# Weight and input blocks as contiguous 512 KB slabs in HBM, in an encoder layer with two attention branches

## What was changed

Each transfer of weights, and each pair of 128-row blocks of `xT`, now reads one contiguous piece of HBM of 128 x 1024 float32 (512 KB). Before, its 128 rows of 4 KB lay 16 KB apart (`xT`, `wg`, `wpa`, `wpb`) or 32 KB apart (`ws`, `wo`). The host packs accordingly. What lands in the tiles, the issuing queue and the order of issue stay. Loads of `xT` that take four or eight row blocks read rows of 8 or 16 KB before and read two or four slabs of 4 KB rows after.

```diff
-    d_xT = nc.dram_tensor("xT", [4, 128, 4096], F32, kind="ExternalInput").ap()
+    d_xT = nc.dram_tensor("xT", [4, 4, 128, 1024], F32, kind="ExternalInput").ap()
-    d_ws = nc.dram_tensor("ws", [128, 8192], F32, kind="ExternalInput").ap()
-    d_wg = nc.dram_tensor("wg", [7, 128, 4096], F32, kind="ExternalInput").ap()
-    d_wpa = nc.dram_tensor("wpa", [128, 4096], F32, kind="ExternalInput").ap()
-    d_wpb = nc.dram_tensor("wpb", [128, 4096], F32, kind="ExternalInput").ap()
-    d_wo = nc.dram_tensor("wo", [128, 8192], F32, kind="ExternalInput").ap()
+    d_ws = nc.dram_tensor("ws", [8, 128, 1024], F32, kind="ExternalInput").ap()
+    d_wg = nc.dram_tensor("wg", [7, 4, 128, 1024], F32, kind="ExternalInput").ap()
+    d_wpa = nc.dram_tensor("wpa", [4, 128, 1024], F32, kind="ExternalInput").ap()
+    d_wpb = nc.dram_tensor("wpb", [4, 128, 1024], F32, kind="ExternalInput").ap()
+    d_wo = nc.dram_tensor("wo", [8, 128, 1024], F32, kind="ExternalInput").ap()
...
         def load_ws(kc, after=()):
-            dma("pool", WS[:, kc, :], d_ws[:, kc * 1024:(kc + 1) * 1024], [RG_SZ] + list(after), [("WS", kc)])
+            dma("pool", WS[:, kc, :], d_ws[kc], [RG_SZ] + list(after), [("WS", kc)])
 
         def load_xt(n, k0, k1, after=()):
-            dma("pool", XT[:, n, k0:k1, :], d_xT[n, :, k0 * 512:k1 * 512].rearrange("p (k t) -> p k t", t=512),
+            dma("pool", XT[:, n, k0:k1, :].rearrange("p (j k) t -> p j (k t)", k=2),
+                d_xT[n, k0 // 2:k1 // 2].rearrange("j p c -> p j c"),
                 list(after), [("XT", n, k) for k in range(k0, k1)])
 
         def wg_piece(g, slot, f):
             dma("pool", WROT[:, slot, f, :, :],
-                d_wg[g, :, f * 1024:(f + 1) * 1024].rearrange("p (k c) -> p k c", c=128), [], [("W", slot, f)])
+                d_wg[g, f].rearrange("p (k c) -> p k c", c=128), [], [("W", slot, f)])
...
-                        "pool", w_[:, q, :], d_[:, q * 1024:(q + 1) * 1024], [RG_W], [(k_, q)]))(w_, d_, k_, q))
+                        "pool", w_[:, q, :], d_[q], [RG_W], [(k_, q)]))(w_, d_, k_, q))
...
+def _slabs(m):
+    return np.ascontiguousarray(m.reshape(128, -1, 1024).transpose(1, 0, 2))
```

More of the change, by code:

```diff
@@ L1059 @@
     QA_, KA_, VA_, ZA_, QB_, KB_, VB_, ZB_, GA_, GB_ = 0, 512, 640, 768, 1280, 1792, 1920, 2048, 2560, 3584
-    ws = _pack(w, _pair_idx(QB_) + _cols(KB_, 128) + _cols(VA_, 128) + _cols(VB_, 128) + _cols(KA_, 128))
+    ws = _slabs(_pack(w, _pair_idx(QB_) + _cols(KB_, 128) + _cols(VA_, 128) + _cols(VB_, 128) + _cols(KA_, 128)))
     groups = [_pair_idx(QA_), _pair_idx(ZB_), _pair_idx(ZA_)]
@@ L1063 @@
         groups.append(_cols(GA_ + 256 * g, 256) + _cols(GB_ + 256 * g, 256))
-    wg = np.stack([np.concatenate([_pack(w, g[128 * f:128 * f + 128]) for f in range(4)], axis=1) for g in groups], axis=0)
+    wg = np.stack([np.stack([_pack(w, g[128 * f:128 * f + 128]) for f in range(4)], axis=0) for g in groups], axis=0)
     rows = np.array(_pair_idx(0), dtype=np.int64)
     every = _cols(0, DM)
-    wpa = _pack(np.asarray(w_proj_a, np.float32)[0][rows], every)
-    wpb = _pack(np.asarray(w_proj_b, np.float32)[0][rows], every)
-    wo = _pack(np.asarray(w_out, np.float32)[0], every)
+    wpa = _slabs(_pack(np.asarray(w_proj_a, np.float32)[0][rows], every))
+    wpb = _slabs(_pack(np.asarray(w_proj_b, np.float32)[0][rows], every))
+    wo = _slabs(_pack(np.asarray(w_out, np.float32)[0], every))
     cvec = np.zeros((128, 20), np.float32)
@@ L1088 @@
         m = dict(shared)
-        m["xT"] = np.ascontiguousarray(x[b].T.reshape(8, 128, 4, 512).transpose(2, 1, 0, 3).reshape(4, 128, 4096))
+        m["xT"] = np.ascontiguousarray(x[b].T.reshape(4, 2, 128, 4, 512).transpose(3, 0, 2, 1, 4).reshape(4, 4, 128, 1024))
         m["x"] = np.ascontiguousarray(x[b])
```

## The program it belongs to

```python
def hybrid_layer(x, w_in, ...):          # x: 8 x 2048 x 1024, float32
    h = x @ w_in
    qa, ka, va, za, qb, kb, vb, zb, ga, gb = jnp.split(h, IN_OFFSETS, axis=-1)
    ya = windowed_sink_attention(qa, ka, va, sink_a)          # 8 heads, 2 key heads, +-128 tokens
    ya = (ya * jax.nn.silu(za)) @ w_proj_a
    qh = axial_rope(rms_norm_heads(qb, qnorm_b), row_idx, col_idx)
    kh = axial_rope(rms_norm_heads(kb, knorm_b), row_idx, col_idx)
    yb = blockwise_global_attention(qh, kh, vb)               # 8 heads, 2 key heads, all tokens
    yb = (yb * jax.nn.silu(zb)) @ w_proj_b
    gate_a = jax.nn.sigmoid(ga + b_gate[:D_MODEL])
    gate_b = jax.nn.sigmoid(gb + b_gate[D_MODEL:])
    y = (gate_a * ya + gate_b * yb) @ w_out
    return layer_norm(DN_ALPHA * x + y, ln_g, ln_b)
```

## Where the time went without the edit

| | before |
|---|---|
| time, median of 3 (lowest to highest) | 644.82 us (644.67 to 645.07) |
| span of the profiled execution, slowest of 8 cores | 643.1 us (641.2 to 643.1) |
| busy TensorE, VectorE, ScalarE, GpSimd | 594.1, 376.0, 390.8, 124.0 us |
| chain that ended last: TensorE; DMA | 81%; 3% |
| TensorE's waits that a DMA ended, all of `xT` | 16.4 us, 3 waits |
| GpSimd's queue | 21520 packets, 39.36 MB written |
| 16 to 32 us: share of the DMA engines; granted TensorE clock | 1.02; 0.79 |
| mean granted TensorE clock, cores 0 to 3; 4 to 7 (medians) | 0.987; 0.989 |

### Its profile

The page is one execution under the profiler, slowest core; times in us unless marked ns, Lnnn a source line. Parts: engine busy times, 40 slices in busy tenths (PEclk is TensorE's granted clock), DMA queues, the critical chain, the costliest instruction groups (busy, mean ns, idle before and its releaser), DMA issues.

```text
span 643.1 us, 15122 instructions; the slowest of 8 cores (641.2 to 643.1 us)
## 1 busy us (share of the span) xinstructions
PE 594.1 (92%) x5128; PEld 236.4 (37%) x5128; DVE 376.0 (58%) x766; ACT 390.8 (61%) x515; POOL 124.0 (19%) x193
## 2 busy tenths in 40 slices
PE   2789988999999999999999999999999999999990
PEld 0346633333333333333333333333333333344440
DVE  3088861335566445446865766467576545698367
ACT  0056668888876576766757576757776787612210
POOL 3267733011011100101111100111011000021022
PEclk9799999999999999999999999999999999999995
DMA  8987908677146424333368146635852443158003
GB/s 123 142 141 111 142 7 150 94 109 142 20 67 110 62 45 67 51 52 54 57 108 166 27 83 110 122 50 102 204 140 34 101 65 52 17 144 172 13 8 125
DMA packets 26780, 57.72 MB, mean 90 GB/s; under 512 B 3024, under 2 KB 5200, under 8 KB 26448
## 3 DMA queue, kind: packets, MB, share of 16 engines
q0 software_dynamic: 21520, 39.36, 42.1%
q1 hardware_dynamic: 5184, 17.38, 8.5%
HBM read 86.65 MB, written 8.39 MB: 148 GB/s over the span
## 4 chain that ended last, share of the span: by engine, by line
PE 81%; DVE 5%; issue 5%; ACT 5%; DMA 3%; POOL 1%; DVEq 0%; ACTq 0%; POOLq 0%
PE PS L257 81%; ACT PT L266 3%; DMA SZ<-ws 2%; DMA XT<-xT 1%; DVE QB L272 1%; PE PS L411 1%; ACT G L266 1%; DVE STT L576 1%; DVE G L272 1%; DVE WR L269 0%; ACT WR L266 0%; DVE QA L272 0%; POOL T L269 0%; DVE TR L820 0%; DVE SS L394 0%
## 5 line engine op out<-in xcount | busy, mean ns | idle before, releaser
L266 ACT ACTIVATE PT<-PS 128x1024 bf16<-128x1024 f32 (+1 forms) x304 | 293.7, 1018 | 93.6 <-PE PS L257 92.6
L257 PE MATMUL PS<-XT,WROT 128*128 128x512 bf16 x896 | 219.5, 380 | 4.3 <-DVE G L272 3.4
L257 PEld LDWEIGHTS PS<-XT,WROT 128*128 128x128 bf16 x896 | 77.4, 98 | 118.1 <-issue 43.2
L276 POOL DMA_DIRECT2D WROT<-wg x100 | 53.4, 536 | 336.1 <-PE PS L257 328.1
L257 PE MATMUL PS<-PT,VX 128*32 128x512 bf16 (+3 forms) x1376 | 97.6, 358 | 1.1 <-ACT WR L266 0.9
L257 PE MATMUL PS<-QB,KB 64*128 64x512 bf16 x512 | 80.4, 381 | 5.9 <-ACT PT L266 5.3
L272 DVE SCALAR_TENSOR_TENSOR G<-G,PS 128x512 f32<-128x512 f32 x64 | 43.1, 681 | 69.1 <-PE PS L257 68.0
L266 ACT ACTIVATE G<-PS,CVH 128x512 f32<-128x512 f32 x64 | 44.1, 689 | 62.0 <-PE PS L257 62.0
L257 PE MATMUL PS<-SZ,XT 128*128 128x384 bf16 (+1 forms) x256 | 57.4, 369 | 16.7 <-DMA XT<-xT 16.4
L257 PE MATMUL PS<-SZ,WR 128*128 128x512 bf16 x256 | 64.0, 380 | 2.1 <-ACT G L266 1.7
L257 PE MATMUL PS<-WR,T 128*128 128x512 bf16 x256 | 60.7, 380 | 0.4 <-DVE T L269 0.2
(11 more groups left out here) (68 smaller groups left out, 443.4 us busy)
## 6 DMA issues: line engine op xcount, KB each, us to landing
WROT<-wg POOLq DMA_DIRECT2D x100, 256.0 KB, 4.6
T<-x SPq DMA_DIRECT2D x8, 512.0 KB, 7.2
out<-T SPq DMA_DIRECT2D x8, 512.0 KB, 4.0
QB<-x SPq DMA_DIRECT2D x6, 512.0 KB, 5.8
out<-QB SPq DMA_DIRECT2D x6, 512.0 KB, 5.2
SZ<-ws POOLq DMA_DIRECT2D x8, 256.0 KB, 9.3
XT<-xT POOLq DMA_DIRECT2D x2, 1024.0 KB, 10.1
WR<-wo POOLq DMA_DIRECT2D x8, 256.0 KB, 6.4
```

What stands on the lines that cost most here:

```text
L257: s.op("pe", lambda e: e.matmul(out, lhsT=lhsT, rhs=rhs, start=start, stop=stop, skip_group_check=skip), reads=reads, writes=writes)
L266: s.op("act", lambda e: e.activation(out=out, in_=in_, func=func, **kw), reads=reads, writes=writes)
L276: s.op(eng, lambda e: e.dma_start(out=out, in_=in_), reads=reads, writes=writes, dma=True)
```

## Expected

The prediction took the opening as transfer-bound, 20.1 us of 645 us, and the rest as mostly TensorE. A quarter of a 1.8 us bound gave 644.82 - 0.5 = 644.3 us, range 641.8 to 646.0 us.

## Timing with the edit

The kernel needs nearly the same time, 0.30% less.

| | before | after |
|---|---|---|
| time, median of 8 runs | 644.88 us | 643.40 us |
| ratio, 95% interval | | 0.9970 (0.9959 to 0.9981) |
| span of the profiled execution, slowest of 8 cores (mean of the 8) | 643.1 us (642.3) | 642.5 us (640.8) |
| copy of `KA`, which ends the opening of the first stage: mean start over the 8 cores | 30.89 us | 29.05 us |
| first matmul that reads `WROT`: mean start over the 8 cores | 81.75 us | 80.21 us |

The change made the kernel 1.5 us faster, 0.3%. All of it is gained in the opening. One of the eight executions after took 739 us, with the cores of one die at a granted clock of 0.81 to 0.82; such executions stand in the medians of this document and are left out of its ratios. The two rows that follow, of the kernel before and of the kernel after, are the matmuls that read `WROT`, from the first start to the last, each on its slowest core.

A forecast was written before the change was run, and what follows sets the result against it.

The forecast's parts named there:

- Only the opening can gain; the steady loads are worth nothing.: Behind the first 20.1 us of transfer waits, 81% of the chain is TensorE; steady weight and later input loads gain nothing.
- The bound on the gain is 9% of 20.1 us, 1.8 us.: Opening waits, 11.70 us weight plus 8.39 us input transfer; strided packets 58 ns per KB against 53 contiguous: at most 1.8 us.
- I expect a quarter of it, 0.5 us.: Expected share of the 1.8 us bound in the opening: 644.82 - 0.5 = 644.3 us.
- An engine that pays per packet and byte, and hardly per jump.: DMA reading of 208 ns per GpSimd packet in the crowded start, 200 ns later: jumps between rows cost hardly anything.
- the jumps cost HBM time while eight cores read at once, 641.5 us: Rival: the opening's 20.1 us of transfer waits shrink by 15% or more, giving 641.5 us; faster had chance 0.33.
- smaller input packets delay the last weight slabs, 646.8 us: Rival: 4 KB pieces of later input loads delay the last weight slabs by 2 us, 646.8 us; slower had chance 0.14.
- TensorE stays fast through the first stage: Condition of the faster rival at 641.5 us: TensorE keeps its speed through the first stage; faster had chance 0.33.

## Review

### Why the time fell by 0.3%, three times the gain that was forecast

The forecast was a gain of 0.5 us, to 644.3 us, in a range of 641.8 to 646.0 us. The kernel took 643.40 us in place of 644.88: the right direction and inside the range, with the gain sized too small.

The main cause: in the crowded opening, rows of `ws` and `xT` that lie 32 and 16 KB apart in HBM are read more slowly than rows 36 and 20 KB apart, or than packed rows, 4 KB apart: 218 ns for a packet against 196 and 199 ns (mean of eight cores, 4 to 20 us). With 4 KB of padding behind each row of these two tensors and nothing else changed, the kernel took 0.9952 (0.9937 to 0.9968) of its time before. The change did the same by packing the rows, 0.9970 (0.9959 to 0.9981). That the rows became contiguous was only the way out of the distance; contiguity by itself earned nothing that a run could show: on one chip the two tensors in slabs took 0.9975 of before, and padded, with loads of the same 4 KB pieces, 0.9962.

That the power of two is what makes 32 and 16 KB slow is not shown. Packed rows lie 4 KB apart, a power of two as well, and are fast. The fast distances (4, 20 and 36 KB) are odd multiples of 4 KB and the slow ones are multiples of 16 KB; a distance such as 48 KB, a multiple of 16 KB and no power of two, would tell the two rules apart and was not run.

- **"Only the opening can gain; the steady loads are worth nothing."** Right. From the first to the last matmul that reads `WROT`, 528.3 to 528.5 us pass on every core, before and after. With `ws` and `xT` alone in slabs the time was 0.9975 (0.9964 to 0.9986) of before.
- **"The bound on the gain is 9% of 20.1 us, 1.8 us."** The size came out, in part by luck. A packet of the opening costs 9% less after the change (218 to 199 ns), and the copy that closes the opening starts 1.84 us sooner on the mean of the cores (30.89 to 29.05 us). But the 9% came from 58 ns per KB in the opening and 53 ns per KB of the contiguous x and output rows from 100 to 560 us, two different stages. The strided packets of GpSimd's own queue cost 200 ns in that later stretch, 54 ns per KB, so the pair mostly priced the opening against the later stretch, and not strided against contiguous rows. Nor is 1.8 us a bound: with the padding alone the same copy started 2.6 us sooner.
- **"I expect a quarter of it, 0.5 us."** This is the step that failed, by its size: the gain was 1.5 us of time (644.88 to 643.40 us), three times as much. The bound was cut to a quarter because packets of the later, steady stage cost 200 ns although they are strided, and because contiguous x blocks landed no sooner. But the steady stage did not price the opening: there, strided and contiguous packets cost 200 ns alike, after as before, while in the opening packets of the same sizes went from 222 to 199 ns (core 0, 4 to 20 us). What the opening cost above the steady stage was put down to crowding; the padding took it away with the crowding left as it was. No row of the forecast showed strided and contiguous packets side by side in the opening, so the quarter had no row behind it.
- **"An engine that pays per packet and byte, and hardly per jump."** Half right. The jump costs nothing that shows where it is 36 or 20 KB: a packet took 199 ns with the padded rows and 199 ns in slabs, against 222 ns at 32 and 16 KB (core 0, 4 to 20 us). What costs is how far apart the rows lie, not that they lie apart.
- **The rival "the jumps cost HBM time while eight cores read at once, 641.5 us"** came nearer in its mechanism, with too large a size: it supposed 15% or more where the opening's rate gained 9%. That eight cores reading at once are needed for it, no run shows.
- **The rival "smaller input packets delay the last weight slabs, 646.8 us"** did not happen. With the later loads of `xT` cut into 4 KB pieces and the distances kept, the kernel took 0.9999 (0.9987 to 1.0011) of its time before. That they cost a little is not shown either: padded rows with the later loads left whole took 0.9952 and with the pieces 0.9962, and the intervals overlap.
- **"TensorE stays fast through the first stage", a condition of that first rival.** Not on every core. In the profile after, three cores ran at a granted clock of 0.79 from 32 to 40 us (before, one), and where that clock was 0.79 the way from the `KA` copy to the first `WROT` matmul took 51.9 us in place of 50.7. So 1.84 us at the copy became 1.54 us at the first such matmul (81.75 to 80.21 us), and 1.5 us at the end.

The Trainium skill, "DMA: Bandwidth & Descriptors", section "Latency and other measured facts", reports for copies between HBM tensors 207 GB/s at a row distance of 512 KiB, 164 at 2 MiB, 103 at 4 and 8 MiB, and 214 at 4 MiB with 4 KiB of padding; it gives the cause, rows that meet in the same channel of the memory, as an inference. The runs here agree on the padding. They show a cost at distances far below those that the page lists, under other conditions (rows of 4 KB, GpSimd's queue, eight cores at once): 16 and 32 KB already cost 10% of what the opening moves (16.26 MB before, 18.00 MB with the padding alone, 4 to 20 us, eight cores). Whether rows meet in the memory is not shown by any run here.

What stays open: whether the distance would cost later too, if strided loads filled the DMA engines there. From 100 to 560 us, where it costs nothing, GpSimd's queue takes 40% of them; from 64 to 80 us they are full (a share of 1.06 on core 1 before), but the transfers issued there are two of 768 KB of the table `biasA`, and 1945 of the 2346 packets are under 2 KB, so this is not the weight slabs. Open too is which of the things that set the opening apart (eight cores starting together, full engines, two streams at 32 and 16 KB at once) is needed. The runs tell only that both streams must be cured.

### What to carry to other kernels

Where a stage waits for transfers that fill the DMA engines, look at the distance between the rows that one transfer reads from HBM; if it is a large power of two, as the 16 and 32 KB here, 4 KB of padding per row are the cheapest thing to try, and need no change beside the tensor's shape and the host's packing. Price such a stage by its own rows: the rate measured where the queue had slack (200 ns for a packet, strided or contiguous) did not show the cost here. And after a gain in an opening, compare the same event on all cores (here the start of one copy) rather than the pieces of a chain, since other transfers come last.

### What was not expected of the hardware

- Curing one of two streams gave little: nothing clear of noise for `ws`, a third of the gain for `xT`. With `ws` alone in slabs, eight cores moved 16.25 MB from 4 to 20 us, as before (16.26), and with `xT` alone 16.84; with both 17.45. The mean span of the cores fell by 0.24, 0.54 and 1.73 us. The gain is not a sum of two.
- Padded rows did at least as well as contiguous ones: 28.25 us for the mean `KA` copy with long padded rows, 29.05 us with slabs.
- The usual packet did not change. By the packet records of all eight cores, 4 to 20 us, half of GpSimd's packets of 2 KB written took 173 ns or less before, after and with the padding alone; the mean fell from 241 to 220 and 217 ns, and the time under which nine in ten stay from 452 to 333 and 346 ns. The distance makes some packets slow, not all.
- The lower clock level, granted for part of 32 to 40 us, cost a core 1.2 us, nearly as much as the whole change earns; in the profile after it decided which core was the slowest (core 6, 642.5 us, with 51.9 us from copy to matmul).
